# The first RMS norm of a two-layer decoder step: column sums of squares by float32 products with ones, x in four transfers, lower bounds and weight splits in another order

## The edit

x comes in four transfers of two blocks each, issued behind the first constants and ahead of the others. For norm 0, TensorE multiplies each squared block with a 128 by 128 matrix of ones in float32 and accumulates over the eight blocks, so that the sum stands on all partitions; the root and the inverse are taken over 260 columns, and h is scaled from SBUF. The additions, the small sums and the spreading are gone for norm 0. On ScalarE the Exp of the lower bounds and the splits of the first four weight tiles move behind the squares, between the parts of the norm and behind it; the lower bounds on VectorE move behind the norm. The other five norms are as before.

```diff
--- before.py
+++ after.py
@@ -2082,7 +2082,7 @@
 
         loaded = sem("constants_loaded")
         const_in = sem("mixer_constants_loaded")
-        x_loaded = sem("x_loaded")
+        x_loaded = [sem(f"x_quarter{j}_loaded") for j in range(4)]
         pages_in = sem("page_ids_loaded")
         setup = sem("setup_done")
         landed = [sem(f"raw{i}_landed") for i in range(2)]
@@ -2210,8 +2210,9 @@
         @block.sync
         def _(sp):
             sp.dma_start(pages[:, :], ins["pages"]).then_inc(pages_in, 16)
-            sp.dma_start(x, ins["x"]).then_inc(x_loaded, 16)
             sp.dma_start(const[:, 0:2 * P], ins["const"][:, 0:2 * P]).then_inc(loaded, 16)
+            for j in range(4):
+                sp.dma_start(x[:, 2 * j:2 * j + 2, :], ins["x"][:, 2 * j:2 * j + 2, :]).then_inc(x_loaded[j], 16)
             sp.dma_start(vecs[:, :].rearrange("p (l n) -> p l n", l=L),
                          ins["vec"].rearrange("l p n -> p l n")).then_inc(loaded, 16)
             sp.dma_start(lbl[:, :], ins["lb"]).then_inc(loaded, 16)
@@ -2436,10 +2437,13 @@
                     if (b, a) == (KD - 2, 1):
                         norm_sums(i + 1, 0)
 
-            for a in range(2):
-                norm_sums(0, a)
-            for a in range(2):
-                norm_spread(0, a)
+            for k in range(KD):
+                pe.wait_ge(sq_done, 2 * k + 2)
+                for a in range(2):
+                    mm = pe.matmul(bank(6 + a)[:, 0:HALF], ones, sq[:, k % 2, a * HALF:(a + 1) * HALF],
+                                   start=(k == 0), stop=(k == KD - 1))
+                mm.then_inc(sum_done, 2)
+            pe.sem_inc(ss_done, 2)
             for l in range(L):
                 ffn(l, 0)
                 for zi in range(10):
@@ -2463,23 +2467,21 @@
         @block.scalar
         def _(act_e):
             act_e.wait_ge(setup, 1)
-            act_e.wait_ge(lbx, 1)
-            act_e.activation(lbw[:, 4:12], lbw[:, 4:12], ACT.Exp).then_inc(lbx, 1)
-            for s in range(2):
-                split_hi(act_e, s - 4, s)
             for k in range(KD):
-                act_e.wait_ge(x_done, 16)
+                act_e.wait_ge(x_loaded[k // 2], 16)
                 if k >= 2:
                     act_e.wait_ge(sum_done, 2 * k - 2)
                 act_e.activation(sq[:, k % 2, :], x[:, k, :], ACT.Square).then_inc(sq_done, 2)
 
-            for s in range(2, 4):
-                split_hi(act_e, s - 4, s)
-
             act_e.dma_start(const[:, 2 * P:NCONST - 512], ins["const"][:, 2 * P:NCONST - 512]).then_inc(const_in, 16)
 
             def roots(i, a):
 
+                if i == 0:
+                    act_e.wait_ge(sum_done, 2 * KD)
+                    act_e.activation(sq_sum[:, a * HALF:(a + 1) * HALF], bank(6 + a)[:, 0:HALF], ACT.Sqrt, bias=eps[:, :],
+                                     scale=1.0 / (KD * P)).then_inc(std_done, 1)
+                    return
                 act_e.wait_ge(ss_done, 2 * i + a + 1)
                 act_e.activation(rstd[:, 4 * a:4 * a + 3], bank(6 + a)[:, 300:303], ACT.Sqrt, bias=eps[:, :],
                                  scale=1.0 / (KD * P)).then_inc(std_done, 1)
@@ -2601,10 +2603,17 @@
                 split(KD - 1)
                 h_highs(i + 1, 1, range(KD))
 
+            split_hi(act_e, -4, 0)
+            root_table()
+            split_hi(act_e, -3, 1)
             for a in range(2):
                 roots(0, a)
-            for a in range(2):
-                h_highs(0, a, range(KD))
+            h_highs(0, 0, range(KD))
+            split_hi(act_e, -2, 2)
+            h_highs(0, 1, range(KD))
+            split_hi(act_e, -1, 3)
+            act_e.wait_ge(lbx, 1)
+            act_e.activation(lbw[:, 4:12], lbw[:, 4:12], ACT.Exp).then_inc(lbx, 1)
             for l in range(L):
                 ffn(l, 0)
                 A.scalar(act_e, l)
@@ -2639,30 +2648,34 @@
             dve.tensor_tensor(e0, a0, mx, ALU.subtract)
             dve.tensor_tensor(e1, a1, mx, ALU.subtract)
             dve.drain().then_inc(lbx, 1)
-            dve.wait_ge(lbx, 2)
-            dve.tensor_tensor(r0, e0, e1, ALU.add)
-            dve.drain()
-            dve.reciprocal(mx, r0)
-            dve.drain()
-            dve.tensor_tensor(e0, e0, mx, ALU.mult)
-            dve.tensor_tensor(e1, e1, mx, ALU.mult)
-            dve.drain()
-            dve.tensor_tensor(lb[:, 0:4], e0, e0, ALU.subtract)
-            dve.tensor_tensor(r0, e0, e1, ALU.add)
-            dve.drain()
-            dve.tensor_tensor(lb[:, 4:8], r0, e0, ALU.subtract)
-            dve.wait_ge(x_loaded, 16)
+
+            def lower_bounds():
+
+                dve.wait_ge(lbx, 2)
+                dve.tensor_tensor(r0, e0, e1, ALU.add)
+                dve.drain()
+                dve.reciprocal(mx, r0)
+                dve.drain()
+                dve.tensor_tensor(e0, e0, mx, ALU.mult)
+                dve.tensor_tensor(e1, e1, mx, ALU.mult)
+                dve.drain()
+                dve.tensor_tensor(lb[:, 0:4], e0, e0, ALU.subtract)
+                dve.tensor_tensor(r0, e0, e1, ALU.add)
+                dve.drain()
+                dve.tensor_tensor(lb[:, 4:8], r0, e0, ALU.subtract)
+
+            for j in range(4):
+                dve.wait_ge(x_loaded[j], 16)
             dve.sem_inc(x_done, 16)
-            dve.memset(sq_sum, 0.0)
-            dve.drain()
-            for k in range(KD):
-                dve.wait_ge(sq_done, 2 * k + 2)
-                dve.tensor_tensor(sq_sum, sq_sum, sq[:, k % 2, :], ALU.add)
-                dve.drain().then_inc(sum_done, 2)
 
             def inverses(i, a):
 
                 dve.wait_ge(std_done, 2 * i + a + 1)
+                if i == 0:
+                    r = sq_sum[:, a * HALF:(a + 1) * HALF]
+                    dve.reciprocal(r, r).then_inc(inv_done, 1)
+                    dve.drain().then_inc(inv_spread, 1)
+                    return
                 dve.reciprocal(rstd[:, 4 * a:4 * a + 3], rstd[:, 4 * a:4 * a + 3]).then_inc(inv_done, 1)
 
             def h_scaled(i, a, k):
@@ -2673,7 +2686,7 @@
                 elif k >= 2:
                     dve.wait_ge(h_done, 16 * i + 8 * a + k - 1)
                 dve.scalar_tensor_tensor(hf[:, k % 2, c], x[:, k, c], scalar_of(("ffn1", "mix", "ffn2")[i % 3], k),
-                                         bank(6 + a)[:, 0:HALF], ALU.mult, ALU.mult).then_inc(hf_done, 1)
+                                         bank(6 + a)[:, 0:HALF] if i else sq_sum[:, c], ALU.mult, ALU.mult).then_inc(hf_done, 1)
 
             def h_low(i, a, k):
 
@@ -2782,6 +2795,7 @@
 
             next_gains(0)
             norm(0)
+            lower_bounds()
             for l in range(L):
                 ffn(l, 0)
                 A.vector(dve, l)
```

## The program it belongs to

```python
def rms_norm(x, g):
    xf = x.astype(jnp.float32)
    y = xf * lax.rsqrt(jnp.mean(xf * xf, axis=-1, keepdims=True) + NORM_EPS)
    return (y * g.astype(jnp.float32)).astype(x.dtype)

def swiglu(x, w_gu, w_down):
    g, u = jnp.split(x @ w_gu, 2, axis=-1)
    return (jax.nn.silu(g) * u) @ w_down

def hgrn_lower_bounds(logits):
    p = jax.nn.softmax(logits.astype(jnp.float32), axis=0)
    return jnp.cumsum(p, axis=0) - p[0]

# decoder_layer
    x = x + 0.5 * swiglu(rms_norm(x, prm['ffn1_norm'][l]), prm['ffn1_w_gu'][l], prm['ffn1_w_down'][l])
    h = rms_norm(x, prm['mix_norm'][l])
    ...
    lb = hgrn_lower_bounds(prm['hg_lb_logits'])[l]
    ...
    x = x + merged @ prm['w_out'][l]
    x = x + 0.5 * swiglu(rms_norm(x, prm['ffn2_norm'][l]), prm['ffn2_w_gu'][l], prm['ffn2_w_down'][l])
```

## The kernel as it stood

| | |
|---|---|
| time, median of 3 | 3262.81 us (3261.07 to 3265.43) |
| profiled execution: span | 3260.5 us |
| TensorE matmuls busy | 3055.2 us (94%) |
| VectorE / ScalarE / GpSimd busy | 1151.2 / 1109.4 / 1140.9 us (35 / 34 / 35%) |
| ScalarE, hi part of one tile (line 2138) | mean 1051 ns |
| ScalarE, loading a function table | 1283 ns |
| ScalarE, Square of one block of x | 0.64 us |
| x to landing, from its issue at 1.14 us | 7.7 us |
| granted TensorE clock, first 60 us | 1.00 |

### Its profile

How to read it: one execution, slowest core, us unless ns; L and a number is a source line. 1 busy time by engine, 2 the same in 40 slices (tenths; PEclk the granted TensorE clock), 3 DMA queues, 4 the chain that set the end, 5 groups by cost and what they waited for, 6 DMA issues and landing times.

```text
span 3260.5 us, 69306 instructions
## 1 busy us (share of the span) xinstructions
PE 3055.2 (94%) x29152; PEld 2620.8 (80%) x29152; DVE 1151.2 (35%) x2268; ACT 1109.4 (34%) x1945; POOL 1140.9 (35%) x664
## 2 busy tenths in 40 slices
PE   6999999987889999999999999898889899999998
PEld 5888878567778887888888887775678688888887
DVE  4222333734264336222232224247243624352210
ACT  4333332451223323333233323335412232343332
POOL 2444331423122343444434343224222124434444
PEclk9999997998898999999999999989898999999999
DMA  4333331100122232333333334211002222323233
GB/s 148 122 129 102 94 139 33 48 27 2 53 91 72 90 119 81 103 96 99 100 117 118 129 95 145 69 48 33 27 2 72 85 78 91 127 78 103 91 97 122
DMA packets 83566, 283.39 MB, mean 87 GB/s; under 512 B 13330, under 2 KB 22418, under 8 KB 80786
## 3 DMA queue, kind: packets, MB, share of 16 engines
q1 hardware_dynamic: 82050, 273.49, 26.0%
q10 hardware_dynamic: 1296, 6.65, 0.5%
HBM read 265.01 MB, written 15.09 MB: 86 GB/s over the span
## 4 chain that ended last, share of the span: by engine, by line
issue 56%; POOL 21%; PE 17%; DVE 3%; ACT 1%; POOLq 1%; DMA 0%; DVEq 0%; ACTq 0%; SPq 0%
POOL w_lo L2142 21%; PE pair L2193 5%; PE pair L408 1%; PE pair L445 1%; PE pair L419 1%; PE pair L298 1%; PE pair L2166 1%; PE pair L394 1%; PE pair L354 1%; PE pair L1059 1%; PE pair L968 1%; DVE arena L1381 1%; PE pair L1061 1%; PE pair L1049 0%; DVE arena L1479 0%
## 5 line engine op out<-in xcount | busy, mean ns | idle before, releaser
L2142 POOL TENSOR_TENSOR w_lo<-raw,w_hi 128x1024 f16<-128x1024 f32 x452 | 1004.0, 2233 | 1842.5 <-ACT w_hi L2138 1842.5
L2166 PE MATMUL pair<-h_hi,w_hi 128*128 128x260 f16 x4192 | 1161.2, 277 | 3.3 <-ACT mixed L483 1.9
L2166 PE MATMUL pair<-h_lo,w_hi 128*128 128x260 f16 x4192 | 1160.7, 277 | 0.0
L2166 PE MATMUL pair<-h_hi,w_lo 128*128 128x260 f16 x4192 | 1160.3, 277 | 0.0
L2166 PE MATMUL pair<-arena,w_hi 128*128 128x260 f16 x4096 | 689.3, 275 | 8.1 <-DVE arena L2754 8.1
L2138 ACT ACTIVATE w_hi<-raw 128x1024 f16<-128x1024 f32 x452 | 463.8, 1051 | 342.9 <-PE pair L2166 208.0
L2166 PE MATMUL pair<-arena,w_lo 128*128 128x260 f16 x2048 | 563.3, 275 | 0.0
L2166 PEld LDWEIGHTS pair<-h_hi,w_hi 128*128 128x128 f16 x4192 | 416.7, 99 | 66.2 <-issue 6.2
L2166 PEld LDWEIGHTS pair<-h_hi,w_lo 128*128 128x128 f16 x4192 | 414.3, 99 | 59.4
L2166 PEld LDWEIGHTS pair<-h_lo,w_hi 128*128 128x128 f16 x4192 | 414.4, 99 | 58.4
L2166 PEld LDWEIGHTS pair<-arena,w_hi 128*128 128x128 f16 x4096 | 401.8, 98 | 64.3 <-DVE arena L2754 9.4
(11 more groups left out here) (418 smaller groups left out, 3370.8 us busy)
## 6 DMA issues: line engine op xcount, KB each, us to landing
raw<-in_w_up SPq DMA_DIRECT2D x180, 512.0 KB, 3.5
raw<-in_w_z SPq DMA_DIRECT2D x84, 512.0 KB, 3.5
raw<-in_w_dn SPq DMA_DIRECT2D x64, 512.0 KB, 3.5
raw<-in_w_mg SPq DMA_DIRECT2D x48, 512.0 KB, 3.5
raw<-in_w_dn SPq DMA_DIRECT2D x32, 384.0 KB, 3.2
raw<-in_w_wb SPq DMA_DIRECT2D x24, 512.0 KB, 3.4
raw<-in_w_out SPq DMA_DIRECT2D x16, 512.0 KB, 3.4
arena<-in_slc_pages SPq DMA_DIRECT2D x32, 128.0 KB, 3.2
```

The source lines that it names most:

```text
L2142: e.tensor_tensor(w_lo[s % 4], raw[s % 2], w_hi[s % 4], ALU.subtract).then_inc(w_split, 1)
L2166: mm = pe.matmul(out, w[s % 4][:, kw, :], xx(kx), start=(first and i == 0 and p == 0), stop=(last and i == len(ks) - 1 and p == 2))
```

## On the chip

Run time stayed within half a per cent, down by 0.21%.

The changed kernel takes 3252.91 us (median of 20 runs, 3242.2 to 3260.05) and the kernel before 3261.14 us (median of 20, 3250.95 to 3265.43). The ratio is 0.9979 with a 95% interval of 0.9969 to 0.9989: a gain of about 7 to 8 us, at the least 3.6. It is clear of noise, and about twice what was forecast. Two executions of one kernel differ by up to 18 us, more than the change brings, so no single pair of times shows anything here.

The account below looks back on a forecast made before the run. TensorE was taken to bound nearly the whole span; the start's terms summed to a second pair at about 44.7 us instead of 48.3, 3.6 us gained, giving 3259.2 us, with a range of 3254.8 to 3263.0.

Parts of the forecast that it names:

- the second pair of feed-forward tiles: Start of the kernel: the next pair of tiles begins at about 44.7 us instead of 48.3, a gain of 3.6 us.
- VectorE's pace in making h: Norm 0: VectorE paces TensorE, seven blocks taking 5.7 us; two halves with a reciprocal between end at about 41.5 us.
- the late weight split of the fourth tile: Behind the norm's last block: ScalarE splits the fourth tile in 1.05 us, then GpSimd needs 2.23 more.
- 10 us earlier first product: Start of the feed-forward: root 0.4, half of a 3.4 us reciprocal and first block 1.4 put it at about 26 us.
- sixteen float32 products: Sums of norm 0 on TensorE: about 0.54 us each, some 9 us in all, ending at about 20 us.
- where 10.1 was taken: Start of the kernel: the constants land at about 10.1 us, ahead of the float32 products.
- ScalarE reached the root: Norm 0: after a split, a table load and a second split (1.05, 1.3, 1.05 us), at about 22.5 us.
- a shift of that moment should reach the end: From the second pair's start to the kernel's end: the 3.6 us earlier start carries through, as TensorE bounds nearly everything.
- The way to the other side: Start of the kernel: half clock and late fetches put the pair at about 51 us, time 3266 us; slower had chance 0.03.

## Looking back

### Why the prediction was wrong

**The start.** It was predicted that the second pair of feed-forward tiles, the moment that passes the gain on, comes at 44.7 instead of 48.3 us, as VectorE's pace in making h, and behind it the late weight split of the fourth tile, eat two thirds of a 10 us earlier first product. Measured: first product at 26.07 us (26 was forecast), pair at 44.47. The terms held: sixteen float32 products took 9.3 us (9 forecast), though from 10.7 us on, where 10.1 was taken, ScalarE reached the root at 22.1 (22.5), the last block was done at 41.7 (41.5). Of the 6.7 us between the two shifts TensorE's wait for the fourth tile was 1.9 and VectorE's pace the rest. In one term there was luck: the steps that the prediction names for VectorE (root, reciprocals, two times seven blocks at 5.7 us and a last one of 1.4) add up to a last block at about 40.5 us and not 41.5, and the 41.7 measured hold 1.3 us in which VectorE stood beside a weight split on GpSimd, which no term had. At 300 us the changed kernel was 3.83 us ahead in one trace and 3.27 in another; 3.6 was forecast.

**The step that failed** is the sentence that a shift of that moment should reach the end, taken as one for one. It did through the dense feed-forward stage, 3.83 us to the hundredth, and then the two mixers turned it into 9.0 and 11.5 us in that trace. The cause of the measured outcome is in two parts. 3.3 to 3.8 us are the earlier pair of tiles; when that tile was held back by some 4 us of copies, the kernel took 3262.7 us beside 3262.3 of the kernel before. The other 4 us or so (the interval of the first comparison reaches down to 3.6 us of gain and that of the second, 3253.5 beside 3262.3, to 3.9, so that either alone leaves next to nothing of it; together, as an estimate, they give 4.7 to 9.8) are TensorE's half clock in the mixers: 266 and 276 us of it in two traces of the changed kernel against 286.7 in both of the kernel before. In the first pair of traces the stretch behind 300 us took 7.65 us less for the same 26160 products, and TensorE's busy time fell by 6.68 us of these 7.65. That this part hangs on when the mixers begin, and not on how the norm is computed, is what runs without the change's code, or with a delay alone, say: the unchanged kernel, with TensorE merely kept at full clock ahead of its first product, was 1.5 us ahead behind the start and gained 5.5 us (3256.2 beside 3262.5; interval 2.6 to 8.5), and with 3.0 us of needless products in the dense stage the changed kernel lost its whole 7 to 8 us (3260.7 beside 3260.3; interval of the ratio 0.9986 to 1.0008). The mean granted clock of all timed runs says the same: without the half clock of the start it is 0.9574 for the changed kernel against 0.9563, and at about 3 us for each 0.001, the slope within the runs of one kernel, this makes 3.4 us (an estimate).

**The size and the range.** 3259.2 us were forecast, in a range from 3254.8, from a median of 3262.81 over three runs; over twenty the kernel before has 3261.14, 1.7 us less. So of the 6.3 us by which the forecast was too high, 1.7 are this median and 4.6 the gain. The range reached 4.4 us down, as much as three executions of the kernel before had spread, and that was too little for the passage through the mixers. Over twenty executions each, the kernel before spreads over 14.5 us and the changed one over 17.9.

**The way to the other side** (float32 products at half clock throughout, TensorE falling back in the second half, late fetches) came in part: the trace of the changed kernel has half clock from 23.8 to 30.7 us, and the float32 products ran at half clock until 13.6. VectorE's pace hid the stretch from 23.8 us: TensorE had caught up at about 33 us and then waited 1.6 us for the next block of h. The fetches behind the fourth tile held nothing up: the lead was 3.83 us at the pair and 3.83 at 300 us.

**What stays open.** No run shows by which rule the moment selects the mixers' time. Later is not always worse: the kernel before with seven needless products (3.0 us) in the dense stage ended only 1.6 us later (interval -2 to +5.5), at a mean clock of 0.9573 instead of 0.9563. Two explanations fell: chance in one trace (the gain came again in new runs), and entering the dense stage at half clock (entered at full clock, but late, the kernel took 3264.6 us). Nor was it measured how much each part of the change gave; the x transfers, the products and the new order were not separated.

### What to carry to other kernels

Follow a lead at one and the same operation through the whole trace before passing it on to the end: a stage in which TensorE's granted clock moves between half and full can double it or swallow it. A gain of a few us upstream of such a stage is partly that stage's answer to a new starting moment, so test it with a pure delay of the same size before crediting the edit. And when work is put off behind a chain, price what waits for it: here 10.5 us of earlier start came down to 3.8, 4.8 of it by VectorE's pace in making the blocks and 1.9 by one tile's split behind them.

### What the runs showed that was not expected

The clock's record has a blind stretch at the start. The windows view gives the kernel before a clock of 1.00 where its float16 products came 0.22 us apart, twice the 0.11 of later:

```profile
36.40:38.70 2.30, 2.30 (x13) 1.68 (x13) 1.79 (x5) 0.81 (x2) 0.00 (x0) 1.00 0.00 0
```

```profile
37.86 0.43 PE L2153 MATMUL pair<-h_hi,w_hi 128*128 128x260 f16 x1
38.08 0.42 PE L2153 MATMUL pair<-h_lo,w_hi 128*128 128x260 f16 x1
...
38.99 0.27 PE L2153 MATMUL pair<-h_hi,w_hi 128*128 128x260 f16 x1
39.11 0.27 PE L2153 MATMUL pair<-h_lo,w_hi 128*128 128x260 f16 x1
```

The record of that trace begins with the first rise, at 38.8 us, and what lies ahead counts as full clock; so the 1.00 given for the first 60 us of the kernel before is not what TensorE had. The changed kernel's first rise comes at 13.6 us, so its slow stretch from 23.8 to 30.7 us does count (0.50 below). So the mean clocks of the two whole runs, 0.955 and 0.957, can't be compared to the last digit: 6.8 us at half clock that count in one and not in the other are 0.001.

```profile
26.10:30.50 4.40, 4.40 (x21) 3.06 (x22) 4.22 (x11) 2.10 (x5) 0.00 (x0) 0.50 0.53 161
```

An operation of VectorE on two SBUF tensors beside a split on GpSimd waits for it: 1.72 us instead of 0.42 in the changed kernel as well, where a tile ran on GpSimd from 32.25 to 34.37 us.

```profile
32.25 2.12 POOL L2142 TENSOR_TENSOR w_lo<-raw,w_hi 128x1024 f16<-128x1024 f32 x1 [7.85 <-ACT w_hi L2138]
```

```profile
32.94 1.72 DVE L2695 TENSOR_TENSOR h_lo<-arena,h_hi 128x260 f16<-128x260 f32 x1
...
35.54 0.43 DVE L2695 TENSOR_TENSOR h_lo<-arena,h_hi 128x260 f16<-128x260 f32 x1
```

The change makes the scaling of h one more operation of this kind, since it now reads the inverse from SBUF and not from PSUM.
